# Two layers of a four-group attention encoder: the differential attention moved ahead of the A and B rows, with projection units between its tiles

## The chip, the cores and the metric

The kernel runs on one core of one Trainium2 chip. The metric is the device time of the whole program in microseconds, the median of the runs. A program has five compute engines that run their own instruction streams: TensorE (PE in the rows; its weight loads PEld), VectorE (DVE), ScalarE (ACT), GpSimd (POOL) and SyncE (SP), which here only issues DMAs. They wait for each other through semaphores. DMAs are carried by 16 engines that all issuers share.

## What is computed

Input x has 1024 tokens of 1024 features. Each of two layers does, in fp32:

```
h = rms_norm(x, g); u = h @ w_in               # 1024 x 1024 by 1024 x 2400
A: 4 query and 2 key/value heads, rms-normed and rotated by row and column
B: latent attention: c_q (192), c_kv (128), k_rope (32); q and kv by two more products
C: s_m = q_m k_m^T * scale - slope * |i - j|, m = 0, 1;  a = softmax(s_0) - lam * softmax(s_1)
   o = a @ v, then rms_norm
D: attention to an 8 x 16 neighbourhood of the 16 x 64 grid, with a relative bias
x = x + rms_norm([A B C D] @ w_out);  x = x + rms_norm(relu(rms_norm(x) @ w_up)^2 @ w_down)
```

All four groups have four heads of 64. The group C is the one that the change moves: its lambda is made of four learned vectors, its query and key have two maps of 32 features for each head.

## The kernel before

**Tiling.** Tokens lie in NT = 8 tiles of P = 128, features in KT = 8 blocks of 128. Every large product is made of three: each operand is held as a high part (rounded to the matmul's format) and a low part (the rest), and high x high, high x low and low x high are added. So a block of 128 rows by 512 columns over all features is 24 matmuls, and a *unit*, 128 output features for all 1024 tokens, is 48 matmuls of 512 columns. High parts are made by ScalarE (a copy that rounds), low parts by VectorE or GpSimd (a subtraction).

**Stages.** A layer is a sequence of blocks; at the end of a block all engines meet. For each layer:

1. `projection_stage` (defined at L231, called at L1682). SP loads rows of w_in, ScalarE and GpSimd split them, TensorE makes the A rows (8 token tiles of 512 columns), the B rows (8 of 352), the value rows of C and D (8 of 512), then eight units: the C queries and keys of head pair 0 (units 0, 1) and pair 1 (2, 3), the D queries and keys (4 to 7). Each finished unit is split into `st_h` (ScalarE, `unit_high`) and `st_l` (VectorE, `unit_low`) and spilled to DRAM as cd_qk (`spill_unit`, L355); the values go to cd_v. A and B rows are normed, rotated and turned back on the way. Between units 5 and 6 TensorE makes B's two rotary query units (`query_unit(2)`, `(3)`); the rotary step (`rope`, L918 to L922, `rope_high`, `rope_low`) then runs on VectorE and ScalarE while TensorE makes units 6 and 7. Behind unit 7 come B's key units, query units 0 and 1 and the head values. In layer 0 the block also holds the opening: x is loaded, normed and turned.
2. `attention_stage("ab")` (L1020, called at L1781): 64 tiles of A's four maps and B's four. SP and GpSimd do something else in it: `fetch_sums` and `make_sums` build 32 combinations of w_down blocks for the MLP; a step is two loads of w_down, four subtractions on GpSimd and two stores. Ahead of the load of sum 17 (SUMS_IN_A), `fetch_first_c` waits for A's last scores (scores_done 32), then loads the C operands of head pair 0 (`load_c_stacks`, 9 DMAs, 5 MB, L1747 and L1750) and lambda's vectors (L1760, L1762); at sum 22 the ALiBi distances are loaded.
3. `difference_stage` (L1241, called at L1826): C's attention, 64 maps in 32 pairs n. For each tile n: two score products into two PSUM pairs (L1285), on VectorE a maximum with the distances added (L1413), on ScalarE two exponentials (L1346), on GpSimd the weighted difference of the two (L1393, L1396), then with a lag of 2 tiles eight turns through TensorE (L197), split by ScalarE (L1360) and VectorE (L1424), and with a lag of 4 the value products (L1304, L1306). SP loads head pair 1, the D operands (24 DMAs of 256 KB, L1806), `seen` (L1789) and 12 strips of the bias (L1796). At the end GpSimd makes the D bias (`mask_bias`, L1814, L1817, 8 operations).
4. `window_stage` (L1461, called at L1857): D's attention.
5. the block of w_out, and the MLP (L2156 to L2695). In the MLP's last part the far four token tiles are finished one after another (`far_sum` L2640, `post_square` L2469, `post_norm` L2614, L2618), then stored.

**Order.** Each engine's order is written out by hand in its function; a wait at the head of an engine's stream holds all that stands behind it. In particular SP's order of DMAs in the projection is: rows, the weights of the next units (`unit(u)`, w_raw, 0.5 MB each) and the spills, and in the C stage TensorE's and the other engines' orders are loops over n with the lags above.

The product loop of a unit and the loop of the C stage on TensorE, as they stand:

```
for n in range(n_all + VALUE_LAG + 1):
    ...scores(n + 1, 0); turn(n - 2, 0); turn(n - 2, 1); scores(n + 1, 1)
    ...finish((n - 4) // 2 - 1) for even n; values((n - 4) // 2, n % 2)
```

## Time and profile before

| | us |
|---|---|
| median of 3 runs | 2885.76 (2885.73 to 2887.87) |
| the profiled execution, its own time | 2882.37 |
| its span | 2880.6 |
| mean granted clock of TensorE | 0.967 of full speed |

Stages by TensorE's first work (the blocks meet a little before), in us from the span's start:

| | layer 0 | layer 1 |
|---|---|---|
| projection | 0 | 1460.8 |
| attention of A and B | 272.9 | 1700.9 |
| attention of C | 485.4 | 1915.0 |
| attention of D | 622.5 | 2052.2 |

Busy shares of the page over the whole span: TensorE 93%, VectorE 66%, ScalarE 47%, GpSimd 18%. They are averages of stages with different limits. In rows of the timeline the first number is the start in us, the second the duration; `x4` after a name counts instructions in the row, and the bracket at the end gives the idle time before it with what ended it. A DMA row on SP is the time that SP took to issue it, not the transfer.

### The profile page before, as it was taken

Reading aid. Unit: us, or ns where it says so; the run is one execution under the profiler, and the core shown is the slowest. Engines: PE = TensorE matmul, PEld = TensorE weight load, DVE = VectorE, ACT = ScalarE, POOL = GpSimd, SP = SyncE. Lnnn points to the kernel's source line nnn. Section 1 sums busy time; section 2 is a strip of 40 time slices with the busy share of each in tenths; the row PEclk is TensorE's granted clock in tenths of the full one; section 3 lists DMA queues with packets and bytes.
Section 4 is the critical chain, followed back from the end, with each engine's and each line's share of the span. In section 5 each row is a group of like instructions: output and inputs, shape, how many; then the busy total and the mean of one; then the engine's idle time right before and its main releaser. Section 6 shows DMA issues by size and latency. Waiting matters only on the chain. (4 is left out here: it accounts for less than half of the span.)

```text
span 2880.6 us, 36563 instructions
## 1 busy us (share of the span) xinstructions
PE 2686.5 (93%) x13768; PEld 2249.1 (78%) x13768; DVE 1889.2 (66%) x2756; ACT 1360.5 (47%) x2344; POOL 531.1 (18%) x479
## 2 busy tenths in 40 slices
PE   7998998987979999999989999989879899999998
PEld 5887997676858887888869879967767688878887
DVE  6514876976688876445773158769766877764456
ACT  4313776975443332433433147669754432334342
POOL 2211534960000000000022224449400000000000
PEclk9999998998989999999989999989989899999999
DMA  6544675452224445766523456854322344467665
GB/s 179 137 135 131 199 213 154 65 147 62 71 90 156 151 146 189 263 212 199 189 70 105 132 151 181 239 137 69 116 67 75 102 148 161 146 208 236 217 203 161
DMA packets 332970, 433.00 MB, mean 150 GB/s; under 512 B 86134, under 2 KB 211834, under 8 KB 332540
## 3 DMA queue, kind: packets, MB, share of 16 engines
q1 hardware_dynamic: 331932, 429.10, 49.4%
q8 instruction: 110, 1.80, 0.3%
q10 hardware_dynamic: 864, 1.57, 0.2%
q14 instruction: 64, 0.52, 0.1%
HBM read 288.00 MB, written 140.86 MB: 149 GB/s over the span
## 5 line engine op out<-in xcount | busy, mean ns | idle before, releaser
L2352 PE MATMUL f_ps<-dn_g 128*128 128x512 f32 x2688 | 614.6, 390 | 10.4 <-DVE dn_g L2589 10.4
L2352 PEld LDWEIGHTS f_ps<-dn_g 128*128 128x128 f32 x2688 | 504.8, 188 | 118.2 <-DVE dn_g L2589 8.2
L2589 DVE TENSOR_TENSOR dn_g<-dn_raw,dn_g 128x2048 fp32r<-128x2048 f32 x112 | 256.5, 2291 | 256.0 <-ACT dn_g L2434 255.8
L2434 ACT ACTIVATE dn_g<-dn_raw 128x2048 fp32r<-128x2048 f32 x112 | 214.6, 1916 | 354.4 <-PE f_ps L2352 279.8
L2342 PE MATMUL f_ps<-hc_h,up_w_h 128*128 128x512 f32 x896 | 352.4, 393 | 25.2 <-DVE up_w_l L2555 18.8
L2342 PE MATMUL f_ps<-hc_h,up_w_l 128*128 128x512 f32 x896 | 351.5, 392 | 0.0
L2342 PEld LDWEIGHTS f_ps<-hc_h,up_w_h 128*128 128x128 f32 x896 | 170.2, 190 | 62.6 <-DVE up_w_l L2555 26.7
L1204 DVE TENSOR_REDUCE nmax_ab<-s_ps_ab 128x1 f32<-128x1024 f32 x128 | 156.7, 1224 | 94.4 <-PE s_ps_ab L1091 94.3
L2342 PE MATMUL f_ps<-hc_ld,up_w_h 128*128 128x512 f32 x512 | 200.8, 392 | 0.0
L2342 PEld LDWEIGHTS f_ps<-hc_h,up_w_l 128*128 128x128 f32 x896 | 170.0, 190 | 35.6
L1158 ACT ACTIVATE pt_h_ab<-t_ps_ab 128x512 fp32r<-128x512 f32 x256 | 139.5, 596 | 87.5 <-PE t_ps_ab L197 87.2
L485 POOL TENSOR_TENSOR w_row_l<-w_row_first,w_row_h 128x512 fp32r<-128x512 f32 x12 | 15.8, 1346 | 850.2 <-ACT w_row_h L623 850.2
L1218 DVE TENSOR_TENSOR pt_l_ab<-t_ps_ab,pt_h_ab 128x512 fp32r<-128x512 f32 x256 | 163.8, 681 | 5.1 <-ACT pt_h_ab L1158 5.1
L1413 DVE CUSTOM_DVE_ANT_0 s_ps_c<-s_ps_c,distance 128x1024 f32<-128x1024 f32 x128 | 156.9, 1227 | 13.1 <-PE s_ps_c L1285 13.0
L1396 POOL TENSOR_TENSOR first_c<-first_c,second_c 128x1024 f32<-128x1024 f32 x64 | 152.7, 2386 | 5.3
L2342 PE MATMUL f_ps<-hc_lf,up_w_h 128*128 128x512 f32 x384 | 150.8, 393 | 0.0
L1176 ACT ACTIVATE prob_ab<-s_ps_ab,nmax_ab 128x1024 f32<-128x1024 f32 x128 | 142.5, 1113 | 5.4 <-DVE nmax_ab L1204 4.9
L197 PE MATMUL t_ps_ab<-ident,prob_ab 128*128 128x128 f32 x1024 | 134.6, 274 | 1.4 <-DVE pt_l_ab L1218 1.4
L197 PEld LDWEIGHTS t_ps_ab<-ident,prob_ab 128*128 128x128 f32 x1024 | 119.9, 141 | 20.3 <-issue 3.4
L2414 ACT ACTIVATE up_w_h<-up_raw 128x512 fp32r<-128x512 f32 x96 | 60.4, 631 | 159.6 <-PE f_ps L2342 159.6
L1285 PE MATMUL s_ps_c<-c_k_s,c_q_s 128*128 128x512 f32 x256 | 99.0, 472 | 29.8 <-ACT first_c L1346 27.5
L512 PE MATMUL u_ps_p<-w_row_h,h_hi 128*128 128x512 f32 x256 | 104.6, 408 | 10.6 <-POOL w_row_l L485 10.5
(301 smaller groups left out, 5985.1 us busy)
## 6 DMA issues: line engine op xcount, KB each, us to landing
act_blocks<-u_stage SPq DMA_DIRECT2D x32, 1792.0 KB, 6.6
dn_raw<-act_blocks SPq DMA_DIRECT2D x112, 512.0 KB, 4.0
mix<-in_w_down SPq DMA_DIRECT2D x128, 256.0 KB, 3.9
down_sums<-mix SPq DMA_DIRECT2D x128, 256.0 KB, 2.9
up_raw<-in_w_up SPq DMA_DIRECT2D x32, 1024.0 KB, 5.6
dn_raw<-down_sums SPq DMA_DIRECT2D x64, 512.0 KB, 5.1
dn_raw<-in_w_down SPq DMA_DIRECT2D x48, 512.0 KB, 4.9
w_raw<-in_w_in SPq DMA_DIRECT2D x16, 512.0 KB, 4.3
```

The costliest lines, as they stand in the source:

```text
L197: last = nc.tensor.transpose(dst[:, i * P:(i + 1) * P], src_of(i), ident[:, :])
L512: last = nc.tensor.matmul(u_ps[:, i % 4, 0:n], x[:, k, tokens(i)], wt[:, k, :], start=(k == 0 and x is h_hi and wt is hi), stop=(k == KT - ...
L1158: nc.scalar.activation(pt_h[:, g % 2, off + k0:off + k1, j * P:(j + 1) * P], turned(p, k0, k1), ACT.Copy).then_inc(S["pt_hi"], 1)
L1176: nc.scalar.activation(prob_of(n)[:, n % 2, 0:cnt * P], s_ps[:, n % 2, 0:cnt * P], ACT.Exp, scale=1.0 if tiles[n % NT][2] is None else -1. ...
L1204: nc.vector.tensor_reduce(nmax[:, n:n + 1], s, AX_X, ALU.max, negate=True) \
L1218: nc.vector.tensor_tensor(pt_l[at], turned(p, k0, k1), pt_h[at], ALU.subtract) \
L1396: nc.gpsimd.tensor_tensor(first[:, n % 3, :], first[:, n % 3, :], second[:, n % 2, :], ALU.add).then_inc(S["combined"], 1)
L1413: nc.vector.tensor_tensor_reduce(out=s_ps[:, r, :], in0=s_ps[:, r, :], in1=bias(n % NT), scale=SLOPES[n // NT], scalar=MIN_START, op0=ALU. ...
L2342: last = nc.tensor.matmul(dst, wt[:, x % RING, k, :], tok, start=(opens[j] and k == 0 and i == 0), stop=(k == KT // 2 - 1 and i == 2), ski ...
L2352: last = nc.tensor.matmul(f_ps[:, bank0[pi] + i, :], lhs[:, n % 4, 0, q, i * P:(i + 1) * P], rhs[:, n % 4, 1, q, :], start=(down_opens[pi] ...
L2434: nc.scalar.activation(g_h[:, n % 4], dn_raw[:, n % 3], ACT.Copy).then_inc(S["d_hi"], 1)
L2589: nc.vector.tensor_tensor(g_l[:, n % 4], dn_raw[:, n % 3], g_h[:, n % 4], ALU.subtract) \
```

## The change

`projection_stage` and `difference_stage` are replaced by `front_stage` and `rows_stage`; the order of a layer becomes

1. `front_stage`: value rows, units 0 to 2 (LEAD = 3), then C's 32 tiles in the same block. The products of units 3 to 7 are ten *fills*, each one half of a unit (24 matmuls of 512 columns into one PSUM bank). Fill 0 runs whole after the first scores, fill 1 at tiles n = 1 and 2, fills 2 to 8 in pieces of eight at the tiles n = 4 to 30 whose n % 4 is 0, 1 or 2, fill 9 at n = 32 and 33. A fill's high and low parts are made at the fourth tile of a group, and it is spilled in a half. C's operands are loaded by head (`load_head`: 8 DMAs of 256 KB and one of 512 KB) and not by pair; the next pair's heads are loaded while the tiles run. C's output goes to DRAM (c_mix). GpSimd makes the low weights of units 6 and 7 behind tiles 4 and 12. Six A rows of w_in are loaded and split at the end.
2. `rows_stage`: A rows, B rows, then B's query units 2 and 3, key units, query units 0 and 1 and head values. The rotary step stands on VectorE behind the four low parts of the keys. There are no C or D units here.
3. `attention_stage("ab")`: ahead of sum 17 it now loads the D operands (24 DMAs) where C's pair 0 was, with a second wait for pv_done 16; ahead of sum 27 `seen` and the 12 bias strips; no distances. `mask_bias` runs on GpSimd behind the sums. After the last sum is stored four loads bring c_mix back.
4. `window_stage` and the rest as before. In the MLP's last part the far tiles' first halves are squared and multiplied by the gain ahead of the last products (`far_square`, `far_gain`), and the last steps and stores work on halves (`near_square`, `far_norm`).

The first rows of the next layer (ROWS_FIRST = 6) are now the value rows' and are loaded in two pieces each. The number of blocks in a layer is the same.

SP's order in the new block:

```diff
+                    unit(3)
+                    spill_unit(0)
+                    unit(4)
+                    spill_unit(1)
+                    load_head(0)
+                    load_head(1)
+                    unit(5)
+                    spill_unit(2)
+                    spill_fill(0)
+                    unit(6)
+                    spill_fill(1)
+                    unit(7)
+                    spill_fill(2)
+                    load_head(2)
+                    spill_mix(0)
+                    spill_fill(3)
+                    spill_fill(4)
+                    load_head(3)
+                    spill_mix(1)
+                    spill_fill(5)
+                    spill_fill(6)
+                    spill_mix(2)
+                    spill_fill(7)
+                    sp.wait_ge(S["max_done"], 2 * N_ALL)
+                    sp.wait_ge(S["fill_done"], 8)
+                    for r in range(A_FIRST):
+                        sp.dma_start(a_source(r), w[r * P:(r + 1) * P, A0:A0 + 8 * HD]).then_inc(S[f"a_row_landed{r // 2}"], 16)
+                    spill_fill(8)
+                    spill_fill(9)
+                    spill_mix(3)
+                    for j in range(2):
+                        sp.wait_ge(S[f"spilled{j}"], 32 * 8)
+                    sp.wait_ge(S["c_spilled"], 16 * NHEAD)
```

The pieces of products, and where they stand on TensorE:

```diff
+                def fill_part(n):
+
+                    if n in (1, 2):
+                        return 1, 12 * (n - 1), 12 * n
+                    if 4 <= n < 31 and n % 4 < 3:
+                        return n // 4 + 1, 8 * (n % 4), 8 * (n % 4) + 8
+                    if n in (32, 33):
+                        return 9, 12 * (n - 32), 12 * (n - 31)
+                    return None
...
+                    def fill(i, lo, hi):
+
+                        u = LEAD + i // 2
+                        if lo == 0:
+                            pe.wait_ge(S["w_lo"], u + 1)
+                            if i >= 1:
+                                pe.wait_ge(S["fill_lo"], i)
+                        for at in range(lo, hi):
+                            k, j = at // 3, at % 3
+                            wt, x_ = ((u_h, h_hi), (u_h, h_lo), (u_l, h_hi))[j]
+                            last = nc.tensor.matmul(fill_ps, wt[u % 3][:, k, :], x_[:, k, half(i)], start=(at == 0),
+                                                    stop=(at == 3 * KT - 1))
+                        if hi == 3 * KT:
+                            last.then_inc(S["fill_done"], 1)
...
+                    scores(0, 0)
+                    scores(0, 1)
+                    fill(0, 0, 3 * KT)
+                    for n in range(N_ALL + VALUE_LAG + 1):
+                        if n + 1 < N_ALL:
+                            scores(n + 1, 0)
+                        if 0 <= n - TURN_LAG < N_ALL:
+                            turn(n - TURN_LAG, 0)
+                            turn(n - TURN_LAG, 1)
+                        if n + 1 < N_ALL:
+                            scores(n + 1, 1)
+                        s = n - VALUE_LAG
+                        if s >= 1 and s % 2 == 0:
+                            finish(s // 2 - 1)
+                        if fill_part(n) is not None:
+                            fill(*fill_part(n))
+                        if 0 <= s < N_ALL:
+                            values(s // 2, s % 2)
```

ScalarE's order around the first tile:

```diff
+                    unit_high(0)
+                    unit_weight_high(3)
+                    unit_high(1)
+                    unit_weight_high(4)
+                    unit_high(2)
+                    unit_weight_high(5)
+                    exponential(0, 0)
+                    exponential(0, 1)
+                    scale_sum(0)
+                    fill_high(0)
+                    for n in range(N_ALL + VALUE_LAG):
+                        if fill_taken(n) is not None:
```

The loads in A and B's attention, cut:

```diff
+            def fetch_d(sp):
                 sp.wait_ge(S["scores_done"], N_MAPS_A * NT)
...
+                sp.wait_ge(S["pv_done"], N_MAPS_A * NT // 2)
...
+            def fetch_biases(sp):
+                sp.wait_ge(S["scores_done"], (N_MAPS_A + 2) * NT)
                 sp.dma_start(seen[:, :], a["seen"]).then_inc(S["const_landed"], 16)
...
+            def fetch_ab(sp):
+                fetch_sums(sp, sum_steps, {SUMS_IN_A: fetch_d, SUMS_IN_A + 10: fetch_biases})
+                for h in range(NHEAD):
+                    sp.dma_start(mix[:, :, (8 + h) * HD:(9 + h) * HD], c_mix[h]).then_inc(S["c_landed"], 16)
                 sp.wait_ge(S["copy_landed"], 16 * 24)
+                sp.wait_ge(S["c_landed"], 16 * NHEAD)
...
+            def pool_in_ab(pool):
+                make_sums(pool, sum_steps)
+                mask_bias(pool)
```

The end of the MLP on VectorE:

```diff
+                    def far_norm(k):
+                        s = HT + k
+                        after(nc.vector.tensor_tensor(far_y[:, :], c_far[:, k, NEAR], g_post[:, NEAR], ALU.mult))
+                        dve.wait_ge(S["yroot_done"], s + 1)
+                        step[0] = rstd(dve, stat[:, 0, s:s + 1], step[0])
+                        dve.wait_ge(S["far_gained"], 1)
+                        dve.wait_ge(S[f"x_landed{s}"], 16)
+                        x = far_residual(s)
+                        for y, part in ((far_y[:, :], NEAR), (c_far[:, k, FAR], FAR)):
+                            nc.vector.scalar_tensor_tensor(out=x[:, part], in0=y, scalar=stat[:, 0, s:s + 1], in1=x[:, part],
+                                                           op0=ALU.mult, op1=ALU.add).then_inc(S["far_added"], 1)
 
```

## Rows read from the trace of the kernel before

**Rows 1.** The page, part 1: busy time, share of the span, instructions.

```profile
PE 2686.5 (93%) x13768; PEld 2249.1 (78%) x13768; DVE 1889.2 (66%) x2756; ACT 1360.5 (47%) x2344; POOL 531.1 (18%) x479
```

**Rows 2.** Windows: stretch, length, busy time of each engine, clock, DMA share, GB/s.

```profile
core 0: us, PE busy (x) PEld busy (x) DVE busy (x) ACT busy (x) POOL busy (x), PEclk, DMA share, GB/s
272.90:485.40 212.50, 208.39 (x1472) 189.18 (x1472) 160.81 (x208) 153.01 (x289) 91.30 (x128) 0.99 0.64 189
485.40:622.50 137.10, 117.01 (x705) 89.50 (x705) 121.17 (x238) 115.50 (x241) 122.33 (x72) 0.94 0.51 92
1460.80:1700.90 240.10, 234.52 (x1116) 197.58 (x1116) 97.87 (x217) 69.66 (x156) 49.67 (x34) 0.98 0.36 107
```

**Rows 3.** Windows inside C's stage of layer 0: its start and a steady stretch.

```profile
485.40:508.40 23.00, 15.87 (x49) 9.73 (x50) 16.47 (x37) 15.84 (x31) 14.26 (x8) 0.63 0.99 206
544.00:580.00 36.00, 33.67 (x217) 26.44 (x217) 35.95 (x70) 34.21 (x73) 34.48 (x20) 1.00 0.40 82
```

**Rows 4.** Grouped lines, 508.4 to 610.4: busy, mean ns, idle before.

```profile
L1413 DVE CUSTOM_DVE_ANT_0 s_ps_c<-s_ps_c,distance 128x1024 f32<-128x1024 f32 x54 | 66.2, 1226 | 0.0
L1396 POOL TENSOR_TENSOR first_c<-first_c,second_c 128x1024 f32<-128x1024 f32 x27 | 64.5, 2389 | 2.3
L1424 DVE TENSOR_TENSOR pt_l_c<-t_ps_c,pt_h_c 128x512 fp32r<-128x512 f32 x56 | 36.3, 686 | 0.5 <-ACT pt_h_c L1360 0.5
...
L197 PE MATMUL t_ps_c<-ident,first_c 128*128 128x128 f32 x218 | 32.2, 283 | 0.9 <-DVE pt_l_c L1424 0.9
```

**Rows 5.** Timeline of TensorE in a unit: two matmuls 36 products apart.

```profile
172.30 0.39 PE L183 MATMUL u_ps_p<-h_hi,w_h 128*128 128x512 f32 x1
...
180.46 0.39 PE L183 MATMUL u_ps_p<-h_hi,w_h 128*128 128x512 f32 x1
```

**Rows 6.** Windows: the first products of layer 1; the projection's tail in layer 0.

```profile
1460.80:1467.00 6.20, 6.20 (x15) 4.84 (x16) 1.19 (x1) 1.40 (x4) 6.07 (x5) 0.50 0.71 176
254.80:272.90 18.10, 12.36 (x62) 9.19 (x60) 13.36 (x11) 11.25 (x12) 0.00 (x0) 0.98 0.72 174
```

**Rows 7.** Timeline of SP's queue at sum 17 of layer 0: start, time to issue.

```profile
363.49 1.76 SPq L1747 DMA_DIRECT2D c_q_s<-cd_qk  x4
...
367.92 11.92 SPq L1760 DMA_DIRECT2D lam_init<-in_lambda_init  x1
```

**Rows 8.** DMA issues, 160 to 620: count, KB each, median us to landing.

```profile
cd_qk<-p_l SPq DMA_DIRECT2D x8, 512.0 KB, 3.8
...
w_raw<-in_w_in SPq DMA_DIRECT2D x4, 512.0 KB, 4.3
c_v_s<-cd_v SPq DMA_DIRECT2D x2, 1024.0 KB, 22.5
```

**Rows 9.** Windows behind the loads of C's pair 0 and of D's operands.

```profile
363.50:389.50 26.00, 26.00 (x187) 23.87 (x186) 19.90 (x26) 18.59 (x35) 0.00 (x0) 1.00 0.99 211
565.00:597.00 32.00, 29.33 (x186) 22.69 (x187) 31.95 (x63) 30.40 (x67) 30.48 (x18) 1.00 0.96 198
```

**Rows 10.** Timeline of GpSimd: sum 17, the last sum, the mask.

```profile
392.95 0.74 POOL L1730 TENSOR_TENSOR mix<-mix 128x256 f32<-128x256 f32 x1 [43.79 <-DMA mix<-in_w_down]
...
460.12 0.73 POOL L1737 TENSOR_TENSOR mix<-mix 128x256 f32<-128x256 f32 x1
...
613.39 1.00 POOL L1814 TENSOR_TENSOR bias_inner<-seen,bias_edge 128x384 f32<-128x384 f32 x1
```

**Rows 11.** Timeline of VectorE: the rotary step's first operation.

```profile
233.09 1.23 DVE L918 SCALAR_TENSOR_TENSOR bh_roped<-t_ps_p,cos_sin 128x1024 f32<-128x1024 f32 x1 [3.91 <-PE t_ps_p L187]
```

**Rows 12.** Timeline of TensorE: A's last value product, layer 0.

```profile
378.73 0.28 PE L1119 MATMUL ot_ps_ab<-pt_l_ab,a_v_s 128*128 128x256 f32 x1
```

**Rows 13.** Timeline of SP's queue in C's stage.

```profile
489.64 11.63 SPq L1789 DMA_DIRECT2D seen<-in_seen  x1
501.31 24.24 SPq L1796 DMA_DIRECT2D bias_edge<-rel_rows  x12
```

**Rows 14.** Timeline of VectorE at the end of layer 1.

```profile
2873.14 1.28 DVE L2614 SCALAR_TENSOR_TENSOR c_far<-c_far,mp_stat,mp_g_post 128x1024 f32<-128x1024 f32 x1
2874.46 1.23 DVE L2618 TENSOR_TENSOR mp_x_late<-mp_x_late,c_far 128x1024 f32<-128x1024 f32 x1
```

1428 lines of the change are left out of this document (743 added, 685 removed).

## Prediction

> **What bounds the kernel now.** The page is read first. Matmuls are busy for 93% of the span [rows 1], so over the whole kernel TensorE is the engine to look at; the view of windows by stage then says where it is not [rows 2]. In A and B's attention it is busy for 208.4 of 212.5 us. In C's stage it is busy for 117.0 of 137.1, at a mean clock of 0.94. So some 20 us of C's stage in each layer are idle time of TensorE, and the change tries to fill them with projection products. The windows inside C's stage part that idle time [rows 3]. The first 23.0 us hold 15.9 us of busy time at clock 0.63, and the steady stretch of 36.0 us holds 33.7. The records of busy time overlap at the ends, so for the steady state I count work by its spacing (below).
>
> The grouped lines of 28 steady tiles (508.4 to 610.4 us, 3.65 us each) show what closes a tile [rows 4]: VectorE has two maxima of 1.226, their two read-outs of 0.142, two low parts of 0.686 and a reciprocal, and no idle time before any of them. GpSimd has 1.20 + 2.39. TensorE's own issue per tile is about 3.0: four score products and eight value products at their spacing (4 x 0.23, 8 x 0.12), eight turns (32.2/28 = 1.15 busy, some 0.9 without overlap), the fold 0.2. **VectorE bounds the tile, and TensorE is idle for about 0.6 us of it.**
>
> **Terms of the sum, per layer.** I place the end of unit 2's products at a time T. The same products before it are the value rows (192 x 0.2267 = 43.5 us) and three units (3 x 10.88 = 32.6; spacing from the two ends of 36 products, 8.16/36 [rows 5]). In layer 1 there is also 2.9 us for the half clock after the block's start, where 15 products take 6.2 us [rows 6]. So T is 1460.8 + 79 = 1539.8 in layer 1. There the block runs from 1460.8 to 1700.9 [rows 2], 18.1 of it the tail without projection products [rows 6]; 222.0 less 79 are 143 from T to the tail, so layer 0, whose tail starts at 254.8, has T near 111.9. These 143 also give what A and B rows take: less five units (54.4) and some 7 for query units, 81.5.
>
> (1) *The five units leave the projection*: 5 x 48 x 0.2267 = 54.4 us of TensorE go there and come back below.
>
> (2) *Before C's first exponential.* C's heads now come straight behind the units that make them. SP's order is unit 3, spill 0, unit 4, spill 1, head 0, head 1, unit 5; and ScalarE's is the high part of unit 2, the high weights of **unit 5**, and only then the first exponential. So the first softmax waits for unit 5's weights, which nobody needs until tile 12, and these are queued behind both heads' operands: 18 DMAs, 5.2 MB. What this costs stands in the trace: the same stacks (5 MB) are issued at 363.49, the tiny lam_init behind them holds SP for 11.92 us, and the value stack lands 22.5 us after its issue [rows 7, 8]; the DMA engines are 99% busy at 211 GB/s in the 26 us from there [rows 9]. SP issues the heads when unit 1's spill has landed, about T - 3.5. So unit 5 lands at T - 3.5 + 26.5 + 2.5, its high part takes 1.05, and the first exponential runs at T + 26.6. A weight load of 0.5 MB lands in 4.3 us where nothing is in front of it [rows 8]. Bounds: T + 11.5 if unit 5 does not hold it (head 0 alone: 13 us of load, scores, maximum), T + 31 if the spills and loads share the engines worse. I take 26.6, the end that the rows of the same loads give. Fill 0 (24 products, 5.4 us) runs in this hole for nothing. Tiles 0 to 3 with fill 1 then take 20.7, where the stage of before took 23.0 from its first scores to tile 4 [rows 3]. Tile 4 begins at T + 47.3.
>
> On these loads the Trainium skill speaks otherwise: "DMA: Bandwidth & Descriptors", section Bandwidth, has 1 MB in 6.15 us (341 GB/s) and names about 358 GB/s as the limit from HBM; by that the 5.2 MB would take some 15 us, and each layer would be 11 us shorter (2924 us in all), which is most of rival A below. The trace disagrees with its 211 GB/s [rows 9], and I go by the trace. The same page, section Two DMAs through the same engine are not ordered, says that descriptors of one queue start in order, which agrees with lam_init's 11.92 us [rows 7].
>
> (3) *Tiles 4 to 31.* Three tiles of four get 8 products (8 x 0.2267 = 1.8 us): TensorE's 3.0 to 3.1 becomes 4.9, over VectorE's 3.65, so these tiles are **TensorE-bound** at about 5.0. The fourth takes the fill out (ScalarE 0.6, VectorE 0.69 [rows 4]) and takes about 3.5, since TensorE catches nothing up but the others do. A group of four is 18.5; seven are 129.5, against 28 x 3.65 = 102.2 before. Floor: 4 x 3.0 + 5.4 = 17.4 a group (-7.5 us in the layer); ceiling 19.5 (+7), if the in-order waits (fill on fill_lo, values on pair_done) leave gaps. Of the 54.4 us moved, only about 0.6 x 28 = 17 can be hidden here at all.
>
> (4) *Drain.* From tile 32 (610.4) to the next block before: 12 us, the end of it being eight mask operations of 1.00 on GpSimd from 613.39, one every 1.08 [rows 10], which move away. Now: fill 9 (5.4 us), finish, divide, the last spill and its landing (3.8 us for a low half [rows 8]), six high parts of A rows: 18.3 us. Rows begin at T + 47.3 + 129.5 + 18.3 = T + 195.
>
> (5) *Rows block.* A and B rows are TensorE-bound as before, 81.5 us, + 2.9 for the half clock after the block change [rows 6] = 84.4. Its tail is longer than before: the rotary step (3 x 1.23 on VectorE, then its high and its low part at about as much, then DMAs of some 4) began at 233.09 [rows 11], under the products of units 6 and 7, which are gone. Before, the tail after the last unit was 18.1 us [rows 6] + about 6 for query units in front; now I count 37.5 in all: 24 + 5 low and high + 4 rotary + 4 landing. Bounds 32 and 43. A and B's attention begins at T + 195.3 + 84.4 + 37.5 = T + 317.2: 429.1 in layer 0, against 272.9.
>
> (6) *A and B's attention ends later than its attention work.* It takes 212.5 us on TensorE and VectorE as before. SP's chain gets longer. Sum 17 starts on GpSimd at 392.95, the last sum's last step at 460.12 [rows 10], and the block ends at 485.4: slack 25 us. The load at sum 17 now waits for pv_done 16 (378.73 [rows 12]) where it waited for scores_done 32 (363.49 [rows 7]): +15.2; its 24 DMAs carry 6.3 MB where 5 MB went (32 us of full engines at 198 GB/s [rows 9]): +4; distance leaves: -3.5; at sum 27, seen and 12 bias DMAs stand in front (24.24 us in C's stage, of which about 9 are spent behind C's loads [rows 13]): +17.3 with seen and the landings; -4 where SP was waiting anyway. Sums end at 460.8 + 28.8 = 489.6 less 1.4 of overlap, then the mask's 8.6 on GpSimd: 496.8, and the block's end with SP's c_mix loads 1.0 later. Against 485.4 that is **+12.4** (13.5 in layer 1, where the same slack is 24). Bounds 0 (the bias DMAs at 0.6 each) and 20.
>
> (7) *C's stage as a block, and D's loads, are gone from their place*; D starts as before. Small terms: 12 issues of half a row for 6 on ScalarE's queue, 0 to 2. MLP end: the two full-width steps after the last root, 1.28 + 1.23 [rows 14], become two half-width ones of 0.69, the squares are halved: -2 in each layer.
>
> **Sum.** Layer 0: D begins at 429.1 + 212.5 + 12.4 = 654.0 against 622.5, +31.5, with the opening's 0.7 +32.2. Layer 1: 1539.8 + 317.2 + 214.1 + 13.5 = 2084.6 against 2052.2, +32.4. Less 4 for the two MLP ends: +60.7. The profiled execution took 2882.4 (span 2880.6), so 2943.1; the median of the runs is 3.4 higher: **2946 us**.
>
> **Rivals.**
> *A, the loads do not hold C.* Price: 2 x 15 us (26.6 to 11.5). For it: engines that serve a later DMA early; against it: lam_init's 11.92 us. Time 2916.
> *B, works as meant, the one on the other side.* Not one mishap but one mechanism: no queue of SP decides anything. Unit 5 and the biases find the DMA engines free, so A's 30 us and (6)'s 26 us fall away, and the tiles sit at TensorE's floor (-15). 2946 - 71 = 2875, faster by 0.4%. It decides from the point where the head loads take under some 12 us and twelve bias DMAs under 8. The rows speak against both.
> *C, SP's chain in A and B is hidden alone.* -26: 2920.
> *D, worse.* Tiles at 19.5 a group and the chain at 20: +14 + 14, and a tail of 43: +11; about 2975.
> *E, the change does not do what it says*, for instance the fills all finish late and pile up in the drain: each fill out of place costs 5.4; 2960.
>
> **Chances.** Forecast 0.42, A 0.14, C 0.14, D 0.13, E 0.05, B 0.12. The range runs from 2896 (both A and C, less a little: 2946 - 30 - 20) to 2976. A measurement of this kernel tells 0.2% from no change; of B's 0.12, 0.10 is faster by more; 0.05 lies within 0.2%; 0.85 is slower.
>
> **What would show it.** (2): TensorE idle about 20 us before the first scores and ScalarE's high part of unit 5 released by w_raw's DMA. (3): steady tiles of 5.0, 5.0, 5.0, 3.5. (5): VectorE's rotary step after the last B row with TensorE idle beside it. (6): GpSimd's mask as the last work of A and B's block, 10 us or more after VectorE's last. It is wrong if the first exponential runs within 15 us of T, if four tiles take under 17 or over 20 us, or if the two engines of A and B's block end before 2 us of each other.

## The result, and the profile after

The changed kernel takes 2971.06 us in the median (2964.96 to 2976.39, 4 runs) beside 2886.48 (2885.73 to 2887.87): a ratio of 1.0292, with a 95% interval of 1.0271 to 1.0312. It is slower by 2.9%. Forecast were 2946, slower, with a range up to 2976. The profiled execution took 2970.46, its span is 2968.6, so the span grew by 88.0 us where the sum had 60.7.

The head of the page of the changed kernel and its busy shares (busy us, share of the span, instructions):

```profile
span 2968.6 us, 36786 instructions
PE 2691.7 (91%) x13768; PEld 2269.5 (76%) x13768; DVE 1888.8 (64%) x2794; ACT 1375.3 (46%) x2374; POOL 531.1 (18%) x479
```

TensorE makes the same 13768 products as in [rows 1] and is busy for 5 us more, at a mean clock of 0.949 instead of 0.967. So the 88 us are waits and time at half clock, no new work. The windows of layer 0 of the changed kernel say where (columns as in [rows 2]: stretch, length, busy time of PE, PEld, DVE, ACT, POOL, clock, DMA share, GB/s). The first five lines are the front block from the end of unit 2: the wait for head 0; the first scores, fill 0 and the wait for the first exponential; tiles 0 to 3; tiles 4 to 30; tile 31 with the drain. The last two are A and B's attention and what comes behind it:

```profile
110.80:121.20 10.40, 0.03 (x1) 0.01 (x1) 1.28 (x1) 1.11 (x1) 0.00 (x0) 0.71 1.08 228
121.20:136.80 15.60, 8.63 (x29) 6.69 (x29) 2.48 (x4) 2.21 (x4) 1.07 (x1) 0.72 1.04 250
136.80:156.60 19.80, 15.45 (x58) 10.83 (x59) 13.11 (x26) 13.88 (x27) 13.72 (x9) 0.77 0.25 75
156.60:282.00 125.40, 120.60 (x749) 104.20 (x750) 105.61 (x208) 104.11 (x211) 101.72 (x57) 1.00 0.30 79
282.00:304.20 22.20, 16.58 (x110) 14.55 (x109) 6.82 (x14) 9.64 (x20) 12.98 (x9) 0.97 0.41 131
...
436.70:650.20 213.50, 208.37 (x1472) 189.15 (x1472) 160.83 (x208) 152.97 (x289) 83.36 (x117) 0.99 0.68 181
650.20:670.80 20.60, 0.00 (x0) 0.00 (x0) 0.00 (x0) 0.00 (x0) 15.74 (x20) 0.52 0.63 172
```

Beside [rows 3] and [rows 2]: in the tiles TensorE is now busy for 96% of the time and VectorE for 84%, where VectorE had 35.95 of 36.00, so the bound has changed hands. A and B's attention is the same 208.4 us of TensorE, but 20.6 us follow in which only GpSimd does anything.

**The wait ahead of C.** The timeline of ScalarE in the changed kernel, around the first exponential (start, duration, and in the bracket the idle time before and what ended it):

```profile
110.87 1.11 ACT L712 ACTIVATE p_h<-t_ps_p,c_scale 128x1024 fp32r<-128x1024 f32 x1 [5.03 <-PE t_ps_p L188]
134.59 1.06 ACT L700 ACTIVATE w_h<-w_raw 128x1024 fp32r<-128x1024 f32 x1 [22.61 <-DMA w_raw<-in_w_in]
135.56 1.10 ACT L765 ACTIVATE first_c<-u_ps_p,nmax_c 128x1024 f32<-128x1024 f32 x1
```

ScalarE stands 22.61 us for unit 5's weights and then makes the first exponential, 24.7 us behind unit 2's end (110.84). TensorE's own idle time in this stretch comes in two parts: 10.39 us until head 0 has landed, then the scores and fill 0, then 6.94 us for that exponential.

**The tail of the rows block.** First the timeline of TensorE, then that of VectorE, in the changed kernel:

```profile
394.55 0.47 PE L184 MATMUL t_ps_p<-b_src_h,bh_w_h 128*128 128x512 f32 x1 [1.26 <-DVE b_src_l L1342]
...
418.14 0.80 PE L184 MATMUL t_ps_p<-b_src_h,bh_w_h 128*128 128x512 f32 x1 [8.14 <-DVE bh_roped L1375]
418.74 0.63 PE L185 MATMUL t_ps_p<-b_src_l,bh_w_h 128*128 128x512 f32 x1
...
436.70 0.76 PE L1490 MATMUL s_ps_ab<-a_k_s,a_q_h 128*128 128x512 f32 x1 [2.64 <-PEq L970]
```

```profile
409.46 4.98 DVE L1392 TENSOR_TENSOR h_lo<-u_ps_p,h_hi 64x1024 fp32r<-64x1024 f32 x4 [15.06 <-ACT h_hi L1237]
414.47 1.23 DVE L1371 SCALAR_TENSOR_TENSOR bh_roped<-t_ps_p,cos_sin 128x1024 f32<-128x1024 f32 x1
```

From 394.55 to A and B's first scores at 436.70 are 42.2 us. TensorE stands 8.14 us for the rotary step, which on VectorE stands behind 4.98 us of key parts; then it comes back at durations of 0.63 where a product of this shape takes 0.39 at full speed. Windows of the same stretch in layer 0:

```profile
400.00:410.00 10.00, 10.00 (x24) 6.68 (x24) 0.54 (x1) 1.56 (x2) 0.00 (x0) 0.56 0.15 29
410.00:418.00 8.00, 0.01 (x1) 0.00 (x0) 7.84 (x7) 2.52 (x3) 0.00 (x0) 0.64 0.00 0
418.00:424.00 6.00, 5.86 (x13) 3.77 (x13) 1.31 (x2) 1.09 (x2) 0.00 (x0) 0.50 0.38 85
424.00:430.00 6.00, 6.00 (x14) 3.91 (x15) 2.44 (x2) 2.32 (x3) 0.00 (x0) 0.50 0.41 90
```

In layer 1 of the same execution the wait is as long, but the products are back at 0.39 some 4 us behind it, where layer 0 needs 14:

```profile
1896.44 0.80 PE L184 MATMUL t_ps_p<-b_src_h,bh_w_h 128*128 128x512 f32 x1 [8.41 <-DVE bh_roped L1375]
...
1900.59 0.39 PE L185 MATMUL t_ps_p<-b_src_l,bh_w_h 64*128 64x512 f32 x1
```

There the stretch from the first rotary query product to the first scores takes 35.2 us and not 42.2. Seven traces of this case have the rows block in this order, fourteen layers: they range over 35.2 to 42.2 us, with a mean of 37.3. Layer 0 above is the longest of them.

**The end of A and B's attention.** GpSimd's timeline in the changed kernel (sum 17, the first sum behind the bias strips, the last sum's last step, the last mask operation), and VectorE's last operation of the block:

```profile
576.97 0.74 POOL L1900 TENSOR_TENSOR mix<-mix 128x256 f32<-128x256 f32 x1 [61.41 <-DMA mix<-in_w_down]
...
640.20 0.74 POOL L1900 TENSOR_TENSOR mix<-mix 128x256 f32<-128x256 f32 x1 [21.34 <-DMA mix<-in_w_down]
...
659.61 0.72 POOL L1907 TENSOR_TENSOR mix<-mix 128x256 f32<-128x256 f32 x1
...
667.78 0.99 POOL L1950 TENSOR_TENSOR bias_edge<-seen,bias_edge 128x384 f32<-128x384 f32 x1
```

```profile
648.24 0.69 DVE L1623 TENSOR_TENSOR mix<-o_ps_ab,z_ab 128x512 f32<-128x512 f32 x1 [3.81 <-PE o_ps_ab L1531]
```

The mask ends at 668.77 and VectorE's work at 648.93. Sum 17, which in [rows 10] came after 43.79 us of idle time, now comes after 61.41.

The terms of the prediction against the two layers, T being the end of unit 2's products (110.84 and 1592.0):

| term | predicted | layer 0 | layer 1 |
|---|---|---|---|
| T, from the layer's start | 111.9 / 79.0 | 110.8 | 78.7 |
| first exponential | T + 26.6 | T + 24.7 | T + 24.3 |
| tile 4 begins on TensorE | T + 47.3 | T + 44.6 | T + 44.5 |
| tiles 4 to 31 | 129.5 | 129.9 | 129.9 |
| drain, from tile 32 | 18.3 | 18.9 | 18.9 |
| rows block starts | T + 195.3 | T + 193.4 | T + 193.3 |
| rows block | 121.9 | 132.5 | 125.6 |
| of it: rows, to the last row product | 84.4 | 85.3 | 85.3 |
| of it: tail behind them | 37.5 | 47.2 | 40.3 |
| A and B's attention, to D's first work, more than before | 12.4 / 13.5 | 21.7 | 19.8 |
| D, w_out, MLP, against before | -2 each | +4.2 | -4.7 |

The 88.0 are +48.4 up to D in layer 0, +4.2 from there to layer 1, +40.1 up to D in layer 1 and -4.7 to the end.

### The profile page after: what moved, and what is told of

It reads as the page before. It is cut to its first block and busy times, and to the rows that moved or that the text cites. A ratio compares the mean times of both kernels' runs of the same rounds, so it can differ in the third digit from the quotient of the medians.

```text
span 2968.6 us, 36786 instructions
## 1 busy us (share of the span) xinstructions
PE 2691.7 (91%) x13768; PEld 2269.5 (76%) x13768; DVE 1888.8 (64%) x2794; ACT 1375.3 (46%) x2374; POOL 531.1 (18%) x479
## 5 line engine op out<-in xcount | busy, mean ns | idle before, releaser
L2500 PE MATMUL f_ps<-dn_g 128*128 128x512 f32 x2688 | 614.3, 390 | 12.4 <-DVE dn_g L2761 12.4
L901 DVE CUSTOM_DVE_ANT_0 u_ps_p<-u_ps_p,distance 128x1024 f32<-128x1024 f32 x128 | 157.1, 1229 | 67.8 <-PE u_ps_p L617 67.1
L504 POOL TENSOR_TENSOR w_row_l<-w_row_first,w_row_h 128x512 fp32r<-128x512 f32 x12 | 15.4, 1320 | 864.3 <-ACT w_row_h L676 864.3
L617 PE MATMUL u_ps_p<-c_k_s,c_q_s 128*128 128x512 f32 x256 | 92.3, 446 | 45.7 <-ACT first_c L765 25.2
L1900 POOL TENSOR_TENSOR mix<-mix 128x256 f32<-128x256 f32 x64 | 47.0, 734 | 384.9 <-DMA mix<-in_w_down 384.3
```

Source lines behind the costliest of these rows:

```text
L617: last = nc.tensor.matmul(s_ps(r)[:, at:at + HALF], ops[h % 2]["q_s"][:, r, tokens(t)], ops[h % 2]["k_s"][:, r, at:at + HALF], start=True, ...
L901: nc.vector.tensor_tensor_reduce(out=s_ps(r), in0=s_ps(r), in1=distance[:, (SEQ - P) - t * P:(SEQ - P) - t * P + SEQ], scale=SLOPES[n // N ...
L2500: last = nc.tensor.matmul(f_ps[:, bank0[pi] + i, :], lhs[:, n % 4, 0, q, i * P:(i + 1) * P], rhs[:, n % 4, 1, q, :], start=(down_opens[pi] ...
```

## The experiments

Each kernel is compared with runs of the kernel before on the same chip. The medians of the kernel before lay between 2881 and 2886 in these groups, so where two versions are compared I use their ratios to it; 0.001 is 2.9 us.

**One line of SP's order** (in the changed kernel):

```diff
                     spill_unit(1)
+                    unit(5)
                     load_head(0)
                     load_head(1)
-                    unit(5)
                     spill_unit(2)
```

> The changed kernel with one line moved: SP loads unit 5's weights ahead of both heads of C instead of behind them. Theory (the first softmax waits for unit 5's weights, queued behind 5.2 MB): ScalarE's high part of unit 5 no longer ends the wait, the first exponential runs some 15 us behind unit 2's last product instead of 24.7, so about 9.5 us less in each layer, 19 in all, 2952. Rival (the 16 engines share what is in flight, and what unit 5 gains the heads lose): the first scores move from 10.4 to about 13 us behind unit 2 and the exponential follows them no earlier than 22 us, under 6 us in all, 2965 or more.

Measured: ratio 1.0293 (1.0271 to 1.0314), where the changed kernel has 1.0292. Nothing is gained, as the rival said, but only the first half of its mechanism is there (the first scores come at 13.5 us behind unit 2 in layer 0 instead of 10.4; the exponential is not held until 22). ScalarE's timeline in this kernel:

```profile
113.32 1.06 ACT L700 ACTIVATE w_h<-w_raw 128x1024 fp32r<-128x1024 f32 x1 [0.82 <-DMA w_raw<-in_w_in]
127.44 1.11 ACT L765 ACTIVATE first_c<-u_ps_p,nmax_c 128x1024 f32<-128x1024 f32 x1 [13.06 <-DVE nmax_c L901]
...
137.70 0.60 ACT L718 ACTIVATE p_h<-t_ps_p 128x512 fp32r<-128x512 f32 x1 [7.69 <-DMA cd_qk<-p_l]
140.25 1.11 ACT L765 ACTIVATE first_c<-u_ps_p,nmax_c 128x1024 f32<-128x1024 f32 x1 [1.95 <-DVE nmax_c L901]
```

The first exponential does come early, 16.1 us behind unit 2's end. But the high part of fill 0 is next in ScalarE's order. It writes the buffer that unit 2's spill must have left, and that spill stands behind head 1's loads. So ScalarE waits 7.69 us there, and tile 5's first maximum starts at 157.11 where it started at 156.99. A second wait behind the same 5.2 MB was hidden by the first. In layer 1 tile 5's first maximum does come 3.4 us earlier (42.6 for 46.0 behind unit 2's end), but the next four tiles take 1.5 us longer, and the rows block begins only 1.0 us earlier.

**Unit 5 and the spills ahead of head 1:**

```diff
                     spill_unit(1)
-                    load_head(0)
-                    load_head(1)
                     unit(5)
+                    load_head(0)
                     spill_unit(2)
                     spill_fill(0)
                     unit(6)
+                    load_head(1)
                     spill_fill(1)
```

> The changed kernel with SP's order unit 5, head 0, spill 2, spill of fill 0, unit 6, head 1. With unit 5 alone moved, the first exponential came 8 us earlier, but tile 1's did not: ScalarE then stood 7.7 us at the high part of fill 0, whose buffer was still to be spilled, and that spill stood behind head 1's loads. Theory (what the first tiles wait for is whatever stands behind the heads' 5.2 MB in SP's order, first unit 5, then unit 2's spill): with both ahead of head 1 tile 4 starts 8 to 10 us earlier in each layer, 2953. Rival (the next thing in the chain takes over again: head 1 too late for tile 8, or unit 6 for fill 6): under 3 us a layer, 2966.

Measured: 2958.59 us, ratio 1.0251 (1.0234 to 1.0269), 12 us less than the changed kernel's 1.0292. Tile 5's first maximum starts 41.1 us behind unit 2's end instead of 46.2 (layer 1: 38.3 for 46.0), and the rows block begins 2.7 and 6.2 us earlier behind it. The mechanism is confirmed at some two thirds of the size. One thing that is left is fill 0 between the first scores and tile 1's: with it ahead of the scores (all orders together, below) tile 5's maximum comes at 38.1 and 33.7.

**The rotary step ahead of the keys' low parts** (VectorE; the same swap for the high parts on ScalarE):

```diff
+                    rope()
+                    rope_low()
                     for e in range(NHEAD):
                         key_low(e)
-                    rope()
-                    rope_low()
```

> The changed kernel with the rotary step of the rows block put ahead of the four low parts of the keys on VectorE, and its high part ahead of the keys' high parts on ScalarE. Theory (TensorE stands 8.1 us waiting for the rotary step, which stands behind 5 us of key parts, and then comes back at half clock): the idle time goes, and the products of query units 0 and 1 run at full clock or nearly; 8 to 12 us less in each layer, 2950 in the middle. Rival (the tail is bound by the half clock that is there before the rotary step, and by the chain of copies behind it, so that the order only swaps the keys' and the queries' turn): 0 to 3 us a layer, 2967.

Measured: 2950.71 us, ratio 1.0231 (1.0216 to 1.0247), 18 us less. TensorE's timeline of this kernel:

```profile
395.87 0.47 PE L184 MATMUL t_ps_p<-b_src_h,bh_w_h 128*128 128x512 f32 x1 [1.26 <-DVE b_src_l L1342]
409.09 0.50 PE L184 MATMUL t_ps_p<-b_src_h,bh_w_h 128*128 128x512 f32 x1 [0.83 <-DVE bh_roped L1375]
424.00 0.77 PE L1490 MATMUL s_ps_ab<-a_k_s,a_q_h 128*128 128x512 f32 x1 [5.43 <-PEq L970]
```

The wait of 8.14 is 0.83, and the tail from 395.87 takes 28.1 us instead of 42.2. Of these 14 us in layer 0, 7.3 are the idle time. The products behind the rotary step now run at full clock (0.50 and not 0.80 for the first) and take 9.5 us for 15.9. The products ahead of it take 12.4 for 15.4, which the swap does not touch: this is where the clock fell in the one execution and the other. At the end 2.8 us are lost again (5.43 for 2.64), since VectorE's last parts now come late. So 14 is too much for the swap. In all six layers of the three traces that have the rotary step first, this tail takes 26.5 to 29.7 us, 27.9 in the mean, against 37.3 for the other order: 9.5 us a layer, which agrees with the 18 us of the medians.

**D's loads at sum 22, bias strips at sum 28:**

```diff
-                fetch_sums(sp, sum_steps, {SUMS_IN_A: fetch_d, SUMS_IN_A + 10: fetch_biases})
+                fetch_sums(sp, sum_steps, {22: fetch_d, 28: fetch_biases})
```

> The changed kernel with the loads of D's operands put ahead of sum 22 instead of 17, and the bias strips ahead of sum 28 instead of 27. Theory (GpSimd stands idle for 61 us at sum 17 because SP waits there for the last value product of A, and then the late sums, the strips and the mask end 20 us behind the attention): five sums run in that hole, the last sum ends 16 to 20 us earlier, and the mask ends within 4 us of VectorE's last; 32 to 40 us less in both layers together, 2935. Rival (the chain is bound by the DMA traffic of the block, 0.68 of its 16 engines, and the sums in the hole slow the others down): no more than 10 us in all, 2961.

Measured: 2925.58 us, ratio 1.0145 (1.0129 to 1.0161), 42 us less, the largest single cause. GpSimd and VectorE in this kernel:

```profile
569.28 0.74 POOL L1900 TENSOR_TENSOR mix<-mix 128x256 f32<-128x256 f32 x1 [39.36 <-DMA mix<-in_w_down]
...
636.85 1.00 POOL L1950 TENSOR_TENSOR bias_edge<-seen,bias_edge 128x384 f32<-128x384 f32 x1
```

```profile
640.29 0.69 DVE L1623 TENSOR_TENSOR mix<-o_ps_ab,z_ab 128x512 f32<-128x512 f32 x1 [3.79 <-PE o_ps_ab L1531]
```

The mask now ends 3.1 us before VectorE. From A and B's first scores (429.66) to D's first work (641.30) are 211.6 us, where the changed kernel has 234.2. Nothing of the sums, loads or mask was removed; five sums run while SP would have waited.

**Two thirds of the products of fills 1 to 9 left out.** The units C's pair 1 and D's are then less exact; splits, spills and loads stay:

```diff
                             k, j = at // 3, at % 3
+                            if i >= 1 and j and at != 3 * KT - 1:
+                                continue
```

> The changed kernel with about two thirds of the products of fills 1 to 9 left out (the ones with a low part), so the C and D keys and queries of units 3 to 7 are less exact. Everything else, the splits, spills and loads, stays. Theory (three tiles of four are bound by TensorE at 4.6 to 5.5 us because of the fills): a group of four tiles falls from 18.8 to VectorE's 15.3, 24 us less for seven groups and 5 to 8 for fills 1 and 9, about 60 in all, 2911. Rival (the products fit into TensorE's idle time, and the longer tile comes from the splits and from waits in the order): under 10 us in all, groups stay over 18, 2963.

Measured: 2930.77 us, ratio 1.0167 (1.0151 to 1.0183), 36 us less, between the two. The timeline of VectorE gives the group: the maximum behind a fill's low part comes once in four tiles. First the changed kernel, then this one:

```profile
191.78 1.21 DVE L901 CUSTOM_DVE_ANT_0 u_ps_p<-u_ps_p,distance 128x1024 f32<-128x1024 f32 x1
...
210.56 1.21 DVE L901 CUSTOM_DVE_ANT_0 u_ps_p<-u_ps_p,distance 128x1024 f32<-128x1024 f32 x1
```

```profile
187.76 1.21 DVE L903 CUSTOM_DVE_ANT_0 u_ps_p<-u_ps_p,distance 128x1024 f32<-128x1024 f32 x1
...
204.94 1.21 DVE L903 CUSTOM_DVE_ANT_0 u_ps_p<-u_ps_p,distance 128x1024 f32<-128x1024 f32 x1
```

A group takes 18.78 us in the one (18.79 in the next three too) and 17.18 in the other, where that group is the longest of twelve: the others take 16.7 to 17.0. Fifteen products less should be 3.4 us; 1.6 to 1.8 came.

**Nearly all of them left out** (`at not in (0, 3 * KT - 1)` in the same place):

> The changed kernel with all but the first and the last product of fills 1 to 9 left out (units 3 to 7 are then far from exact); splits, spills and loads stay. The run before it left two thirds out and a group of four tiles fell only from 18.8 to 17.0 us, where 16 products less are 3.6 us. Theory (TensorE's products are one half of the group and the other half is the new order itself: ScalarE and VectorE take the fill out, values wait for the division on VectorE, turns for low parts): a group stays at 15.8 to 16.6 us, well over the 14.6 of four tiles of the kernel before. Rival (TensorE alone): 14.6 to 15.3, VectorE's own work.

Measured, one run: 2928.89 us. VectorE again:

```profile
187.19 1.21 DVE L903 CUSTOM_DVE_ANT_0 u_ps_p<-u_ps_p,distance 128x1024 f32<-128x1024 f32 x1
...
204.15 1.21 DVE L903 CUSTOM_DVE_ANT_0 u_ps_p<-u_ps_p,distance 128x1024 f32<-128x1024 f32 x1
```

The group is 16.96 us, the same. So with the products gone the new order has a floor of its own near 17.0, over the 14.6 of four tiles of the kernel before. (I expected 15.8 to 16.6; both theories were too low.) The products of a fill cost only 1.8 us above that floor. What the floor is made of stands in VectorE's idle time in this kernel: from 170 to 238 us, four groups, it is 6.2 us in eight waits, all for score products, as in the first row below. The other 15.4 us of a group are VectorE's work: the 14.6 of four tiles before and 0.7 for the fill's low part. (In the changed kernel these waits are 11.9 us in four groups, which is how TensorE's products lengthen the tiles.) TensorE in turn waits ahead of these scores, which names a candidate, in the second row:

```profile
194.08 1.23 DVE L903 CUSTOM_DVE_ANT_0 u_ps_p<-u_ps_p,distance 128x1024 f32<-128x1024 f32 x1 [0.65 <-PE u_ps_p L619]
...
200.65 0.36 PE L640 MATMUL t_ps_p<-pt_h_c,c_v_s 128*128 128x256 f32 x1 [0.94 <-DVE mix_c L924]
```

**The division earlier**, with two thirds of the products left out as above:

```diff
+                        s = n - VALUE_LAG
+                        if s >= 1 and s % 2 == 0:
+                            divide(s // 2 - 1)
                         if n + 1 < N_ALL:
                             maximum(n + 1, 1)
-                        s = n - VALUE_LAG
-                        if s >= 1 and s % 2 == 0:
-                            divide(s // 2 - 1)
```

> The run with two thirds of the products of fills 1 to 9 left out, and the division of C's output (VectorE, L922 of the changed kernel) put ahead of the tile's second maximum. With two thirds left out and with nearly all left out a group of four tiles took the same 17.0 us, and TensorE stood 0.5 and 0.95 us at the values, waiting for the division. Theory (the new order has a floor of its own at 17.0, made by that wait, since turned value sums and the folded output share a PSUM bank): the group falls by 0.8 to 1.6 us, to 15.4 to 16.2. Rival (the floor is made by VectorE's order as such, two maxima apart with the fill's low part between them): 16.8 to 17.2 as before, or longer, since VectorE now waits for the fold.

Measured, one run: 2931.56 us; the rows block of layer 0 starts at 285.1 instead of 289.3, and that of layer 1 is 4.0 us earlier in its layer too. The groups, from VectorE:

```profile
170.59 1.21 DVE L903 CUSTOM_DVE_ANT_0 u_ps_p<-u_ps_p,distance 128x1024 f32<-128x1024 f32 x1
...
186.85 1.21 DVE L903 CUSTOM_DVE_ANT_0 u_ps_p<-u_ps_p,distance 128x1024 f32<-128x1024 f32 x1
...
203.79 1.21 DVE L903 CUSTOM_DVE_ANT_0 u_ps_p<-u_ps_p,distance 128x1024 f32<-128x1024 f32 x1
```

16.26 and 16.94, against 16.98 and 17.18; over the twelve groups of the trace the mean is 16.4 against 16.9. The wait for the division is a part of the floor, 0.5 us in the mean and 0.7 in most groups, and not the most of it. Its single time does not show the gain, so this run settles no more than the trace of its tiles. Of the 1.7 us that 16.26 still stands over 14.6, 0.7 is the fill's low part, and most of the rest is a new wait: VectorE now stands 3.1 us in four groups for the fold ahead of the division. To give the folded output a PSUM bank of its own was not tried.

**The MLP's new end alone, on the kernel before:**

```diff
-                    post_square(HT)
+                    near_square(0)
...
-                    post_norm(HT)
+                    far_norm(0)
...
+                    far_gain()
```

> The kernel before with only the new end of the MLP: the far tiles' first halves squared and multiplied by the gain ahead of the last products, the last steps and stores in halves. Everything else stays. Theory (two half-width steps of 0.75 and a half square take the place of 1.28 + 1.23 and a full square behind the last product): 2 to 2.5 us behind the last product of each layer, and the store starts earlier in a half; 4 to 5 us in all, 2881. Rival (in layer 0 the next rows' chain hides it, and the early squares delay the last tiles' sums): under 2 us, 2884.

Measured: 2880.50 us beside 2881.06, ratio 0.9999 (0.9990 to 1.0008): no gain. The profile shows both halves of it. Behind the last sum of layer 1 the end is shorter: 2867.24 to 2874.8, 7.6 us, where the kernel before has 9.9 (2870.71 to 2880.6). In layer 0 the end to the next layer's first product is 1.5 us shorter (14.8 and 16.3), but the four early squares on ScalarE stand ahead of the last weights' high part. TensorE waits there, in this kernel and in the kernel before:

```profile
1427.23 2.36 PE L2358 MATMUL f_ps<-dn_g 128*128 128x512 f32 x6 [2.57 <-DVE dn_g L2619]
```

```profile
1424.38 1.66 PE L2352 MATMUL f_ps<-dn_g 128*128 128x512 f32 x6 [1.14 <-DVE dn_g L2589]
```

1.4 us of new wait against 1.5 saved. That leaves 2.3 us of layer 1, which the interval (2.6 us to either side) cannot tell from nothing.

**All orders together:** SP's order, the rotary step first, D's loads at 22 and strips at 28, and

```diff
+                    fill(0, 0, 3 * KT)
                     scores(0, 0)
                     scores(0, 1)
-                    fill(0, 0, 3 * KT)
```

> The three orders together (SP's in the front block, the rotary step ahead of the keys, D's loads at sum 22 and strips at 28), and fill 0 ahead of the first scores, where TensorE waits for head 0. Theory (they are separate waits one after another): 2971 less 20 less 45 less 18 less 4, 2884, the same as the kernel before within 8 us. Rival (the gains overlap, as the three single runs also differ by how long TensorE's clock stays at its half, and sums become late again once the attention starts warm): 2900 or more.

Measured: 2887.20 us, ratio 1.0014 (1.0005 to 1.0024), 80 us less than the changed kernel. The three single gains are 12 + 18 + 42 = 72; that the other 8 come from fill 0 in the hole and what it does to the clock is likely (tile 5 begins 3 to 5 us earlier than with SP's order alone) but was not run by itself. The waits are separate, and with them mended the change costs 4 us (1 to 7) instead of 84.

**The keys' products first, and fill 1 in the hole too.** The first takes the rotary step's place back and swaps TensorE's products (`key_unit` ahead of `query_unit(2)`, `query_unit(3)`); the second adds `fill(1, 0, 3 * KT)` behind fill 0, in the bank that the value products use from tile 4 on.

> The version with all orders together, but in the rows block TensorE makes the two key units ahead of the two rotary query units (VectorE and ScalarE then keep the changed kernel's own order, keys first). Theory (with the rotary step first the tail of the rows block is bound by VectorE, 19 us without a gap from the rotary step to the last values, since four low parts of the keys run behind it while TensorE's last products wait; with keys first they run under the rotary query products): 4 to 5 us less in each layer, 2878, under the kernel before's 2885 or 2881. Rival (the two rotary query products end 3 to 6 us later at half clock and take back the whole gain): within 3 us of 2887.

> The same, and fill 1 whole ahead of the first scores too, in the PSUM bank that the value products use from tile 4 on. Theory (TensorE waits 8 us there for head 0's operands, and fill 1's 24 products, which lengthen tiles 1 and 2, fit into it whole): 3 to 4 us less in each layer again, 2871, faster than the kernel before by 0.3 to 0.5%. Rival (tiles 1 and 2 are bound by their chain through ScalarE and GpSimd and by the half clock, not by the 12 products): within 2 us of the run beside it.

Measured: 1.0047 (1.0035 to 1.0060) and 1.0044 (1.0030 to 1.0057). Both theories missed: keys first lose 9 us against the version before it, and fill 1 in the hole adds nothing that these intervals could show. TensorE in the first of the two:

```profile
388.52 0.77 PE L184 MATMUL u_ps_p<-b_src_h,bh_w_h 128*128 128x512 f32 x1 [1.22 <-issue]
403.48 0.79 PE L184 MATMUL t_ps_p<-b_src_h,bh_w_h 128*128 128x512 f32 x1 [3.79 <-DVE bh_roped L1375]
417.56 0.77 PE L1490 MATMUL s_ps_ab<-a_k_s,a_q_h 128*128 128x512 f32 x1 [3.19 <-PEq L970]
```

VectorE has less to do behind the rotary step, as meant, but TensorE waits 3.79 us for that step instead of 0.85. The products behind it start at half clock (0.79 against 0.50), and the tail is 29.0 us against 26.6 (in layer 1 31.3 against 29.7). That is 4 us in both layers; the other 5 of the 9 are not explained by these traces.

**Rotary step first, with fill 1 in the hole:**

> All orders together with the rotary step first (as in the version at 2887, not keys first), and fill 1 ahead of the first scores. Theory (separate waits; keys first cost 2 to 3 us a layer because TensorE's two idle stretches there keep its clock at the half, and fill 1 in the hole gives 1 to 2 a layer): 0 to 4 us under the version at 2887, so 2884, level with the kernel before within 0.1%. Rival (fill 1 in the hole gives nothing, since tiles 1 to 3 are bound by their chain): 2888, a ratio of 1.0014 to the kernel before as without it.

Measured: 2886.85 us beside 2885.46, ratio 1.0008 (0.9999 to 1.0017). This is the lowest ratio of any form of the change that I ran (it cannot be told from the 1.0014 without fill 1), and it is level with the kernel before. None beats it.

Its trace says why filling idle time does not pay even so. In layer 1, the front block (value rows, units and C) takes 262.5 us, where value rows, units and the C stage of the kernel before took 268.6: 6.1 us less, of some 20 us of idle time. The rows block takes 119.9, where the A and B rows (84.5) and the tail without units 6 and 7 (24.3, my estimate: 46.1 us from the first rotary query product to the scores, less 96 products at the 0.2267 of [rows 5]) took 108.8: 11.0 more. Of these, 5.1 us pass between the last row product and the first rotary query product, while the last B row is normed and turned (value rows ran there before), and 5.4 are the longer tail. The layer up to D is 4.9 us longer.

## Why the prediction was right, and where its terms were off

The direction, the mechanism and the places held; the sum was short by 27 us: terms (5) and (6) lack 30, and the others had 3 too many. The range held with 5 us to spare because (2) to (4) came 2 us a layer under their sum, and not because (5) and (6) were bounded well: in layer 0 both lie over their bounds.

- **(2), the wait for unit 5.** Right in size (24.7 and 24.3 for 26.6) and in cause, by ScalarE's row. One sign did not come as it was written: TensorE was to be idle for about 20 us before the first scores, and it waited 10.39 there and 6.94 behind fill 0. Wrong as a price: rival A gave 15 us a layer for the loads not holding C. Taking the one wait away gave nothing; only with the spill moved too did 6 us a layer come, and 8 and 12 in the two layers with fill 0 first (38.1 and 33.7 us from unit 2's end to tile 5's maximum for 46.2 and 46.0). The row of a wait says what ended it, not what would have ended it next. The DMA engines moved 228 to 250 GB/s in this stretch. That is more than the 211 of [rows 9], which fits with unit 5 coming 2 us early. It stays under the 341 GB/s that the Trainium skill gives for a load of 1 MB ("DMA: Bandwidth & Descriptors", section Bandwidth); the trace of the change bears its own number out, not that one.
- **(3), the tiles.** 18.79 for 18.5: right, and so is the pattern (5.9, 4.6, 5.0 and 3.3 us on TensorE for 5.0, 5.0, 5.0 and 3.5). Its reason was only half right. Leaving products out shows that TensorE is the bound in the whole change, but what lies under it is not VectorE's 3.65 a tile: the new order's floor is 17.0 a group.
- **(4), the drain,** took 18.9 for 18.3, and rows began 2 us earlier than summed.
- **(5), the rows block.** The first term that was mis-sized. The rows took 85.3 for 84.4. The tail behind them was put at 37.5 (bounds 32 and 43) and took 47.2 in layer 0 and 40.3 in layer 1. The chain was there (low parts, rotary step, landings), but it was summed with products at full clock and with only part of TensorE's waits. TensorE stands 8.14 and 8.41 us for the rotary step, and 22 us of layer 0's products in the windows above ran at 0.50 to 0.56. The runs with the rotary step first show what its place costs, 9 to 10 us a layer. By the mean of the fourteen layers the tail is 42.4, so about 5 us of layer 0's miss are not of the order but of where the clock fell in this execution.
- **(6), the end of A and B's attention.** The second term that was mis-sized: +21.7 and +19.8 for 12.4 and 13.5, at the bound of 20 or over it. The wait for pv_done was right: sum 17 starts 20.2 us later in the block, for 19.2. From there to the last sum 15.5 us came on top, where I had 8.4, made of 17.3 for the strips less 3.5 for the distances, 4 for SP's own waits and 1.4 of overlap. The strips cost 18.3 on SP and 21.34 of GpSimd's idle time; what I took off for SP's waits and the overlap was not to be had. That moving the loads gives 42 us says that the whole of it was avoidable.
- **(7), the MLP's end.** -2 in each layer was predicted. Alone it gives -2.3 in layer 1 and nothing in layer 0, for a reason that the sum did not look for: what stands behind the early squares on ScalarE. The +4.2 of layer 0 is one execution's: from D's first work to layer 1's first product the traces of all twelve versions with this code range over 837.4 to 842.5 us, 840.1 in the mean, where the one trace of the kernel before has 838.3. So a part of it is this execution's, and the gain of 2 is not to be seen in layer 0.

Rival B, works as meant, put the change without its waits at 2875, 0.4% faster; with all the waits found here mended it is level at best, so B was too good by more than its two queues: its tiles at TensorE's floor of 17.4 a group did not come either (18.79 in every version with all products, but for the first group). C and A each describe one mended wait, and D's mechanisms are the ones that came, in (5) and (6) and not in the tiles. D's own terms are added up wrongly: 14 + 14 + 11 over 2946 are 2985, and not 2975. The measured 2971 lies between the forecast and that.

## What to carry to other kernels

A wait that is removed shows the next one behind the same transfer: before a price is put on it, list everything that stands behind that transfer on its queue and who needs each. A job that runs beside the main work (here the sums) has to be costed at each place where its queue waits, and where it waits for the main work anyway, other steps can be moved ahead of that wait for nothing. Work that is moved to fill idle time leaves a place where it covered something else; here value rows had covered the last B row's norm and two units a rotary step, and even with every order mended that costs 11 us in a layer, where filling some 20 us of idle time gives back 6. A difference that is read from one trace should be looked at in the other layer and in the other versions with the same code first: of 14 us that one swap seemed to give, about 9.5 were its own.

## What the runs showed of the hardware

After a wait of 8.14 us with nothing on TensorE its products came back at 0.80 and 0.63 us instead of 0.39 and stayed there for some 14 us (clock 0.50, the level of 1.2 GHz), so that this wait cost nearly twice its length (the products behind it took 15.9 us, and 9.5 in the run with the rotary step first). In layer 1 of the same execution a wait of 8.41 in the same place was followed by only 4 us at that level. So the wait's own length does not tell the price: by these two it is 2 to 6 us on top. A wait of 0.83 in the same place left the next products at full clock. Twelve strips of 64 KB with short rows took SP 17.67 us to issue in A and B's attention, for 24.24 behind C's loads in [rows 13]. Two versions that differ in one place differ also by where the clock falls: single executions of one kernel spread over up to 11 us, and one stretch of the same code, the tail of the rows block, over 7.
